# An expert's down weights in one 4 MB transfer, its hidden values turned by sixteen small products

**Trace summary.** How to read it: one execution, slowest core, us unless ns; L and a number is a source line. 1 busy time by engine, 2 the same in 40 slices (tenths; PEclk the granted TensorE clock), 3 DMA queues, 4 the chain that set the end, 5 groups by cost and what they waited for, 6 DMA issues and landing times.

```text
span 1372.9 us, 16330 instructions
## 1 busy us (share of the span) xinstructions
PE 1309.8 (95%) x6648; PEld 695.1 (51%) x6648; DVE 524.9 (38%) x779; ACT 315.4 (23%) x436; POOL 60.4 (4%) x73
## 2 busy tenths in 40 slices
PE   9989999999999989899899989989889899999998
PEld 7656686433343334333333333334333336998997
DVE  4997674222222122221222112212221227866764
ACT  5366643101011011010101101001010115632631
POOL 2232110000000000000000000000000001000000
PEclk9999999999999999999999999999999999999999
DMA  9997777999999999999999999999999998446430
GB/s 333 387 354 271 253 290 314 415 427 438 430 427 433 427 436 430 431 431 426 435 426 436 430 427 435 427 435 430 427 434 427 435 418 313 155 170 207 157 125 31
DMA packets 69508, 498.80 MB, mean 363 GB/s; under 512 B 6280, under 2 KB 7771, under 8 KB 51803
## 3 DMA queue, kind: packets, MB, share of 16 engines
q1 hardware_dynamic: 68330, 496.06, 87.9%
q0 software_dynamic: 704, 2.10, 0.5%
q10 hardware_dynamic: 432, 0.07, 0.0%
HBM read 497.06 MB, written 1.05 MB: 363 GB/s over the span
## 4 chain that ended last, share of the span: by engine, by line
PE 64%; DMA 27%; DVE 4%; ACT 2%; issue 1%; POOL 1%; SPq 1%; DVEq 0%; POOLq 0%; ACTq 0%
PE ps L2079 32%; DMA ring<-in_w_gate_up_dram 25%; PE ps L1763 5%; PE ps L1765 5%; PE ps L1764 5%; PE ps L2073 4%; PE ps L2067 3%; PE ps L2301 1%; DMA ring<-in_w_in_dram 1%; PE ps L2215 1%; PE ps L2083 1%; POOL st L659 1%; DMA const<-in_consts_dram 1%; PE ps L1802 1%; PE ps L1803 1%
## 5 line engine op out<-in xcount | busy, mean ns | idle before, releaser
L2079 PE MATMUL ps<-ring,arena 128*64 128x512 f32 x2304 | 527.8, 612 | 37.8 <-DMA ring<-in_w_gate_up_dram 37.8
L2079 PEld LDWEIGHTS ps<-ring,arena 128*64 128x64 f32 x2304 | 162.8, 140 | 364.8 <-issue 320.2
L2079 PE MATMUL ps<-arena 128*64 128x512 f32 x768 | 171.5, 599 | 5.8 <-issue 5.7
L1474 DVE TENSOR_SCALAR arena<-ps 128x512 f32<-128x512 f32 x32 | 22.1, 692 | 345.0 <-PE ps L2079 345.0
L894 ACT ACTIVATE arena<-arena 128x512 f32<-128x512 f32 x32 | 20.2, 630 | 428.7 <-DVE arena L1474 428.7
L2079 PEld LDWEIGHTS ps<-arena 128*64 128x64 f32 x768 | 54.5, 138 | 110.9 <-issue 109.5
L1448 DVE TENSOR_TENSOR X<-X,ps 128x1024 f32<-128x1024 f32 x34 | 41.4, 1218 | 168.4 <-PE ps L2073 168.4
L1765 PE MATMUL ps<-arena_highs,w_low 128*128 128x256 f32 x320 | 89.8, 281 | 0.0
L1453 DVE COPY arena<-ps 64x512 f32<-64x512 f32 x32 | 22.0, 689 | 171.0 <-PE ps L2079 171.0
L903 ACT COPY arena<-ps 64x512 f32<-64x512 f32 x32 | 18.6, 581 | 231.6 <-PE ps L2079 231.6
L2073 PE MATMUL ps<-arena 128*128 128x512 f32 x136 | 67.1, 617 | 0.0
(11 more groups left out here) (329 smaller groups left out, 1601.8 us busy)
## 6 DMA issues: line engine op xcount, KB each, us to landing
ring<-in_w_gate_up_dram SPq DMA_DIRECT2D x41, 4096.0 KB, 31.1
ring<-in_w_down_dram SPq DMA_DIRECT2D x48, 2048.0 KB, 28.9
arena<-in_w_gate_up_dram SPq DMA_DIRECT2D x14, 4096.0 KB, 31.2
ring<-in_w_in_dram SPq DMA_DIRECT2D x37, 1024.0 KB, 7.0
arena<-in_w_down_dram SPq DMA_DIRECT2D x15, 2048.0 KB, 29.5
ring<-in_w_gate_up_dram SPq DMA_DIRECT2D x14, 2048.0 KB, 13.4
ring<-in_w_ada_dram SPq DMA_DIRECT2D x24, 1024.0 KB, 14.4
ring<-in_w_out_dram SPq DMA_DIRECT2D x12, 1024.0 KB, 6.1
```

The lines of the kernel that those rows point to most:

```text
L1474: V.tensor_scalar(glu, ps[:, 0, :], LIMIT, None, ALU.min).then_inc(s["g_ready"], 1)
L2079: last = T.matmul(ps[at:at + CAP, bank, :], lhsT, w(g), start=False, stop=stop)
```

**Old kernel.**

- device time, median of 3 runs: 1373.77 us (1371.48 to 1373.91)
- the profiled execution: 1374.73 us, of which the span is 1372.9 us
- TensorE matmuls busy: 1309.8 us, 95%
- weight loads of TensorE: 695.1 us, 51% (beside the matmuls)
- VectorE, ScalarE, GpSimd busy: 524.9, 315.4, 60.4 us
- read from HBM: 497.06 MB, 363 GB/s over the span
- granted clock of TensorE, mean: 0.982

**Task.**

```
logits = hf @ w_router + b_router            # 256 tokens, 32 experts
top_vals, top_idx = lax.top_k(logits, 4); top_w = softmax(top_vals)
for each expert e, on the tokens that chose it:
    gu = x @ w_gate_up[e] + b_gate_up[e]     # w_gate_up[e]: 1024 x 2048, 8 MB
    g, u = gu[:, :1024], gu[:, 1024:]
    g = minimum(g, 7.0); u = clip(u, -7.0, 7.0)
    h = (u + 1.0) * (g * sigmoid(1.702 * g))
    y = h @ w_down[e] + b_down[e]            # w_down[e]: 1024 x 1024, 4 MB
    out[tokens] += top_w * y
```

**Patch.**

- The down weights are viewed as `(p j) n` with eight rows of 4 KB per partition: all of an expert's down block is one contiguous 32 KB piece per partition. Feature f of the 1024 now lies on partition f / 8, piece f mod 8.
- From the fifth expert on a down block is one transfer of 4 MB into one big bin, issued by `load_two` when both of its bins are free. Experts 0 to 3 keep two transfers of 2 MB (16 KB per partition, in another order of features), and so does the last expert's block: 2 MB, then twice 1 MB.
- `hidden_columns` makes sixteen products of 64 columns with halves of the identity instead of four transposes: for each of eight j, 64 columns of `hid` are the weights, and two products put the two halves of the features on the lower and the upper 64 partitions of bank 4. A float32 product is two instructions of TensorE, a transpose one.
- `down` waits for the whole block, and runs over eight j. `chunk_used2` is counted up after the fourth and the eighth, so as often as before.
- Semaphores: the down blocks of the first quad land on semaphores of their own in part (`early_down`), and each down block has one of `down_in[0]`, `down_in[1]`; the last expert's pieces land on `down_in[2]`, `down_in[3]` and `down_in[1]`.

```diff
         def landed3(m):
-            return 16 * (m // SLOTS3 + 1) + 16 * (m % SLOTS3 <= len(early_in)) + 16 * (m % SLOTS3 == LAST_LANDED)
+            return 16 * (m // SLOTS3 + 1) + 16 + 16 * (m % SLOTS3 == LAST_LANDED)
...
+        def down_place(s):
+            return big_bins[s % BINS // 2].rearrange("p a (b n) -> p (a b) n", b=2)
...
-        dn_v = t["w_down"].rearrange("a e (f p j) n -> (a e) f p j n", f=2, j=4)
+        dn_v = t["w_down"].rearrange("a e (p j) n -> (a e) p j n", j=8)
...
-                    src = dn_v[ds(e, 1), q - 4].rearrange("e p j n -> (e p) j n")
-                    sp.dma_start(two.rearrange("p a (b n) -> p (a b) n", b=2), src).then_inc(down_in[s % 4], 16)
+                    src = dn_v[ds(e, 1)].rearrange("e p j n -> (e p) j n")[:, 4 * (q - 4):4 * (q - 4) + 4, :]
+                    sp.dma_start(two.rearrange("p a (b n) -> p (a b) n", b=2), src
+                                 ).then_inc(landed or (down_in[s // 2 % 2] if s % 2 else early_down[down_ordinal(s)]), 16)
             def load_two(e0, s):
                 pair, r = s // (2 * GROUPS), s % (2 * GROUPS)
+                if not of_gates(s):
+                    src = dn_v[ds(e0 + (2 * pair + (r - 8) // 2), 1)].rearrange("e p j n -> (e p) j n")
+                    sp.dma_start(down_place(s), src).then_inc(down_in[s // 2 % 2], 16)
+                    return
...
-                for j, landed in ((0, down_in[s % 4]), (1, gates_in[2])):
-                    sp.dma_start(two[:, j, :].rearrange("p (b n) -> p b n", b=2), src[:, 2 * j:2 * j + 2, :]
+                for j, landed in ((0, down_in[3]), (1, down_in[1])):
+                    sp.dma_start(two[:, j, :].rearrange("p (b n) -> p b n", b=2), dn_v[e + one][:, 4 + 2 * j:6 + 2 * j, :]
                                  ).then_inc(landed, 16)
...
-                    elif not of_gates(s):
+                    elif last_quad and s == PER_QUAD - 2:
                         used(s)
-                        load(e, s)
+                        load(e, s, landed=down_in[2])
                     elif s % 2:
                         used(s)
                         load_two(e, s - 1)
...
-                    h4 = hid.rearrange("p (q j) -> p j q", j=4)
-                    for j in range(4):
-                        last = T.transpose(ps[:, 4, j * P:j * P + P], h4[:, j, :], ident)
+                    h8 = hid.rearrange("p (q j) -> p j q", j=8)
+                    for j in range(8):
+                        for at in (slice(0, CAP), slice(CAP, 2 * CAP)):
+                            last = T.matmul(ps[at, 4, j * CAP:j * CAP + CAP], h8[:, j, :], ident[:, at], start=True, stop=True)
...
-                    for f in range(2):
-                        w = loaded(s0 + 8 + 2 * e + f).rearrange("p a (b n) -> p (a b) n", b=2)
-                        for j in range(4):
-                            if e and f and j == 2 and last_pair:
-                                pe.wait_ge(gates_in[2], quads * 32 + 64)
-                            last = side_by_side(5, hidT[:, j * P + f * CAP:j * P + f * CAP + CAP],
-                                                lambda g: w[:, j, g * 512:g * 512 + 512], e, f == 1 and j == 3)
-                        last.then_inc(s["chunk_used2"], 1)
+                    k = s0 + 8 + 2 * e
+                    w = down_place(k)
+                    if e and last_pair:
+                        pe.wait_ge(down_in[2], 16)
+                    else:
+                        loaded(k)
+                    for j in range(8):
+                        if e and last_pair and j == 4:
+                            pe.wait_ge(down_in[3], 32)
+                        if e and last_pair and j == 6:
+                            loaded(k)
+                        last = side_by_side(5, hidT[:, j * CAP:j * CAP + CAP],
+                                            lambda g: w[:, j, g * 512:g * 512 + 512], e, j == 7)
+                        if j % 4 == 3:
+                            last.then_inc(s["chunk_used2"], 1)
...
                     if not of_gates(k):
-                        pe.wait_ge(down_in[k % 4], i * 32 + 16 * (k // (2 * GROUPS) + 1))
+                        pe.wait_ge(down_in[k // 2 % 2], i * 32 + 16 * (k // (2 * GROUPS) + 1))
+                        pe.wait_ge(early_down[down_ordinal(k)], 16)
```

More of the change, by code:

```diff
@@ L265, in build @@
         ring3 = [sem(f"ring3_{i}") for i in range(SLOTS3)]
-        early_in, w_first = ring3[:BINS // 2], ring3[BINS // 2]
+        early_in, w_first, early_down = ring3[:BINS // 2], ring3[BINS // 2], ring3[BINS // 2 + 1:] + down_in[3:]
         LAST_FIRST, LAST_LANDED = 2 * GROUPS, 3
@@ L456, in of_gates, with down_ordinal @@
             return s % (2 * GROUPS) < 8
+        def down_place(s):
+            return big_bins[s % BINS // 2].rearrange("p a (b n) -> p (a b) n", b=2)
+        def down_ordinal(s):
+            return 2 * (s // (2 * GROUPS)) + (s % (2 * GROUPS) - 8) // 2
         def slot1(n, a, b):
@@ L562, in load_halves @@
                 one, q, two = place(s)
-                src = dn_v[e + one, q - 4]
-                for j, landed in ((0, down_in[s % 4]), (1, gates_in[2])):
-                    sp.dma_start(two[:, j, :].rearrange("p (b n) -> p b n", b=2), src[:, 2 * j:2 * j + 2, :]
+                for j, landed in ((0, down_in[3]), (1, down_in[1])):
+                    sp.dma_start(two[:, j, :].rearrange("p (b n) -> p b n", b=2), dn_v[e + one][:, 4 + 2 * j:6 + 2 * j, :]
                                  ).then_inc(landed, 16)
```

**Outcome.** New time over old: 1.0022, so close to no change.

The changed kernel takes 1377.01 us in the median (1374.80 to 1377.90), against 1373.77 before: the ratio is 1.0022, with a 95% interval of 1.0012 to 1.0031. It is slower by 3.2 us, a little more than the 2.7 us that I had called no change. The profiled execution took 1377.01 us with a span of 1375.2, 2.3 more than the one before; that one lay 1.0 us above its kernel's median, this one is the median itself.

What follows compares the result with a forecast made beforehand. Weight transfers were taken to bound the stage, by 5.3 us a pair over TensorE. +0.25 (whole D0, after 2.1 won) and +0.5 (second turn) on the profiled 1374.73 make 1375.5, 1374.6 as median; range 1371.2 to 1378.5.

Steps and rivals of the forecast that it cites:

- rival 1: In the turn: the sixteen products run one after another, +1.4 us a turn, time 1375.5; chance 0.12.
- rival 3: Last pair: the clock falls in the wait for D0, which takes 8.46 instead of 7.09 us; 1376.0; chance 0.12.
- The transfers: Stage's loop: 4 MB down blocks save 0.155 us a pair, 2.1 us over experts 4 to 30.
- The fixed part of a transfer: Skill's 2.0 us per transfer: 27 fewer would save 54 us, giving 1320; rejected from the trace, chance 0.01 for 1320.
- The last D0: Last pair's first down block: must land whole, so it starts at 1122.2, 0.25 us later than before.
- The turn: Sixteen products replacing four transposes per expert: 0.93 us, 0.45 to 0.5 more; hidden mid-stage, the last one costs 0.5.
- Issue and free bins: SP's wait for both bins issues a first half some 3.4 us later; queue cover hides it, cost nothing.
- The sum: Whole kernel: +0.25 for D0 whole, after the 2.1 us won, and +0.5 for the second turn make +0.75 us.
- Rivals 2 and 4: Stage: TensorE becomes the bound, 1410 us, chance 0.05; the 4 MB block still takes 9.79 us, 1376.7, chance 0.06.
- Rival 5: Loop's down blocks: contiguous 4 MB takes 9.64 us, winning 2.0 us more, 1372.6; chance 0.05 together with the 54 us.

Runs made afterwards that it cites:

- the last D0 in halves: Changed kernel with the down block of expert 30 (D0 of the last pair) as two 2 MB transfers again: 1373.64 us, ratio 1.0001 to before.
- the filler: Changed kernel with two extra, unused products of 512 columns between G1b and D0 of the last pair: 1375.38 us, ratio 1.0014 to before.
- neighbouring columns: Changed kernel with VectorE writing hidden values piece by piece, so each product's 64 weight columns lie side by side: 1375.94 us, ratio 1.0017 to before.
- the best kernel: Changed kernel with D0 of the last pair in halves, hidden values written piece by piece, and last-pair G0b and G1b in halves: 1370.39 us, ratio 0.9979.

**Why the prediction was right, and where it was off.**

The time lay in the range, but 2.4 us above the 1374.6 forecast. The sum had +0.75 us, measured were +3.2. The range reached that far only for the sake of rivals 1 and 3: together they gave 1376.9, close to the 1377.0 measured. The slow D0 of rival 3 is in the profile, the serial products of rival 1 are not what made the turn long, so that this figure is met is in part luck.

- **The transfers: right.** 58.29 us a pair for 58.27. With the end's losses taken away the larger blocks bring 1.6 us of the 2.1 forecast.
- **The fixed part of a transfer (the 1320 us): it did not occur, as expected.** 27 fewer transfers gave under 2 us, not 54; the trace disagrees with that rule. The Trainium skill (DMA: Bandwidth & Descriptors, Anatomy of one DMA) gives its fit for transfers issued from GpSimd, and SP issues these.
- **The last D0: right in its place, a little small in the sum.** I had it wait for its landing at 1122.2 behind a G1b of 1112.5; it started at 1121.38 behind 1111.61, 9.77 us apart where I had 9.7. In the sum a whole D0 costs 2.35 us (the 2.1 won and 0.25 more); by the ratios it costs 2.9 with the products and 2.5 with the transposes. The slow clock behind that wait, which I had put down as a rival with 0.12, is 1.56 us in this profile. It stood in two of the three profiles with a wait of that length, so how often it falls, and what it adds to the median, stays open.
- **The turn: mis-sized, and this is the largest miss.** I took 0.93 to 1.0 us, 0.5 over the transposes; it took 2.05, 1.3 over. The step that failed is the price of a product by the columns that it moves alone. With the stride gone the turn takes 1.10 us, 0.034 an instruction; one by one, at my price, they would take 0.058 each, so the products run two at a time there, and rival 1 is not needed. The changed kernel's own 0.064 us an instruction couldn't have told that. The limit quoted with rival 1 from the Trainium skill (TensorE: Matmul & The Clock Gate, Back-to-back issue gap), about 62 ns for each matmul that is decoded in software, does not show here: 0.034 us is below it. The transposes' own load, 213 ns beside 192 in the gather, stood in the trace of before, and I hadn't asked why it was longer. A small slip besides: 0.84 ns a column makes 0.054 us for 64 columns, where the sum has 0.058.
- **Issue and free bins: right in the loop, but a term put at nothing at its start.** No transfer came late in the loop. For the first pair I had said that the transfers run full whatever the turn does. There the issue behind the first turn came at 260.59 with the products and landed 9.6 us later; in the kernel before it came at 259.95 and landed 11.7 later, straight behind its forerunner:

```profile
260.59 3.76 SPq L552 DMA_DIRECT2D arena<-in_w_gate_up_dram  x2
```

The forerunner was issued at 255.29 and landed at 264.2 in the changed kernel, so this one landed 6.0 us behind it instead of 4.9, a gap of 1.1. The other profiles bear it out. The issue comes 5.3 us after its forerunner's with the turn of 2.05 us and 4.2 to 4.4 with a turn of 1.1 us or less. The landings are 5.8 us apart with the last D0 in halves and in the kernel before with the products, but 4.9 with the filler, whose forerunner landed later; in all eight profiles with a short turn they are 4.8 to 5.0 apart. From 260 us on the transfers run full, so nothing behind it can be expected to make such a gap good. The times fit: kernels that differ by the long turn against the transposes differ by 2.1, 1.7 and 1.4 per thousand (before, the whole change, D0 in halves), 1.9 to 2.9 us, where the last turn explains 1.2 to 1.3. That the gap makes up the difference is likely, but no run closes it alone.

- **The sum, mended.** Step by step, by the ratios: the larger blocks bring 1.3 per thousand (1.8 us; forecast 2.1), the products cost 1.4 (1.9 us; forecast 0.5), the whole D0 costs 2.1 (2.9 us; forecast 2.35). Together that is 2.2 per thousand, 3.0 us. The first step is uncertain by 1.2 us, the others by some 1.8 us each. In the two profiles D0 starts 0.6 us earlier than before instead of 0.25 later, loses 1.56 by the clock, and the turn adds 1.33: together 2.3 us. The profile of before lay 1.0 above its median, and with that it is 3.3 for the 3.2 measured.
- **Rivals 2 and 4 did not occur;** TensorE stands in waits from 625 us on, and the 4 MB block takes 9.72. Rival 5, a block faster than the gate blocks, isn't there either.

**What to carry to other kernels.**

In a stage that the transfers bound, a larger transfer wins a little in each (here 0.08 us in 9.7) and loses once, at the end, where the last consumer waits for a whole block: make the blocks large in the loop and small in the last round, and look at what the engine's clock does behind that last wait. Look at the start of the stage as well: while the queue is still short, work ahead of a freed bin can leave a gap between two transfers, though the same work is free later. Price a small product by its weight load too, with the stride of its columns; if they lie apart, let the engine that writes them, and has the time, put them side by side.

**What the runs showed of the hardware that I had not expected.**

- A load of 64 columns of float32 weights takes 138 ns with the columns side by side and 216 with 32 bytes between them; one of 128 columns 140 and 213 with 16 bytes, when the other operand is the identity of a transpose. A pair of instructions of side-by-side products of 64 by 64, each product being two instructions, comes every 0.07 us in the one case and 0.13 in the other (35.4 and 65.5 us for 512 pairs of instructions).
- VectorE's product of 128 by 512 float32, in and out, takes 0.69 us in order and 1.06 when it writes with a stride of 256 bytes.
- Behind waits of TensorE of 0.5 to 1.5 us no block of the changed kernel's stage ran slowly. Behind 2.24 and 2.25 us ahead of the last D0 the clock fell to 1.2 GHz for some microseconds in two of three profiles, behind 2.1 to 2.25 us in seven of the twelve cases with neighbouring columns (the third profile's last D0 among the other five), and once behind 1.74 us (the profile with the filler).
- In a full queue one landing is now and then 1 to 1.6 us late, and all behind it keep the delay. In the window where this happened in the best kernel, the queue for instructions has a packet of 16 KB:

```profile
q8 instruction: 1, 0.02, 2.2%
```

Such a packet also falls between 1111 and 1121 us with the last D0 in halves, where no landing is late, so whether the packet has to do with it stays open; it wasn't tried.
